# Grouping the attention blocks of a hybrid decoder step by head instead of by block pair

## The diff under test

The four score matrices of step u were the blocks 2u and 2u+1 of both heads of the pair; now they are the four blocks 4(u // 2) to 4(u // 2) + 3 of the one head u % 2. The order of the matmuls in `scores` and `values` follows: before, neighbouring matmuls alternated between head 0 and head 1, that is between the two halves of the array's rows (scores: `rows`, or `HD * p:HD * p + HD`) or of its columns (values: output partitions `HD * p:HD * p + HD`); now all matmuls of a step are of one head, and in `values` the own-block and the previous-block matmul of each block follow one another. `sample_values` is reordered in the same way, with the same matrices in each step. The first block of a head has no previous block: its part is set to NEG in steps 0 and 1 (128 columns each) where it was set in step 0 (256 columns), and the copy of ScalarE has three matrices in steps 0 and 1 where it had two in step 0 and four in step 1. With one head in a step there is one sink per partition, so VectorE's two operations with the sink become `tensor_scalar` with a per-partition scalar.

```diff
--- before.py
+++ after.py
@@ -601,13 +601,13 @@
 
             def scores(g, jj, u):
 
+                p, hh = u % 2, u // 2
                 pe.wait_ge(s_free, 17 * g + 4 * jj + u + 1)
-                for b in (2 * u, 2 * u + 1):
+                for i in range(4):
+                    b = 4 * hh + i
                     lo = BLK if b == 0 else 0
-                    for p in range(2):
-                        rows = slice(HD * p, HD * p + HD)
-                        mm = pe.matmul(s_qk[:, 2 * p + b % 2, lo:2 * BLK], qf[rows, BLK * b:BLK * b + BLK],
-                                       kd[rows, BLK * (b - 1) + lo:BLK * b + BLK], start=True, stop=True)
+                    mm = pe.matmul(s_qk[:, i, lo:2 * BLK], qf[HD * p:HD * p + HD, BLK * b:BLK * b + BLK],
+                                   kd[HD * p:HD * p + HD, BLK * (b - 1) + lo:BLK * b + BLK], start=True, stop=True)
                 mm.then_inc(s_done, 1)
 
             def turn(g, jj, u):
@@ -619,17 +619,14 @@
                 mm.then_inc(pt_done, 1)
 
             def values(g, jj, u):
-
+                p, hh = u % 2, u // 2
                 pe.wait_ge(pt_read, 17 * g + 4 * jj + u + 2)
-                for b in (2 * u, 2 * u + 1):
-                    at = BLK * (b % 4)
-                    for p in range(2):
-                        mm = pe.matmul(z_even[HD * p:HD * p + HD, 1 + u // 2, at:at + BLK], vd[:, b, :],
-                                       pc[:, 2 * p + b % 2, :], start=True, stop=(b == 0))
+                for i in range(4):
+                    b = 4 * hh + i
+                    o = z_even[HD * p:HD * p + HD, 1 + hh, BLK * i:BLK * i + BLK]
+                    mm = pe.matmul(o, vd[:, b, :], pc[:, i, :], start=True, stop=(b == 0))
                     if b > 0:
-                        for p in range(2):
-                            mm = pe.matmul(z_even[HD * p:HD * p + HD, 1 + u // 2, at:at + BLK], vd[:, b - 1, :],
-                                           pp[:, 2 * p + b % 2, :], start=False, stop=True)
+                        mm = pe.matmul(o, vd[:, b - 1, :], pp[:, i, :], start=False, stop=True)
                 mm.then_inc(pv_done, 1)
 
             def sample_scores(g):
@@ -653,14 +650,13 @@
                 pe.wait_ge(pt_read, 17 * g + 16 + 2)
                 pe.wait_ge(o_read, 9 * g + 7 + 1)
                 pe.sem_inc(pe_passed, 1)
-                for b in range(SB):
-                    bh, r = b // 4, b % 4
-                    for p in range(2):
-                        pe.matmul(z_even[HD * p:HD * p + HD, 1, 32 * b:32 * b + 32], vc[:, b, :],
-                                  pp[:, 2 * p + bh, 32 * r:32 * r + 32], start=True, stop=False)
-                    for p in range(2):
-                        mm = pe.matmul(z_even[HD * p:HD * p + HD, 1, 32 * b:32 * b + 32], vn[0:SS, b, :],
-                                       pc[0:SS, 2 * p + bh, 32 * r:32 * r + 32], start=False, stop=True)
+                for i in range(4):
+                    p, bh = i // 2, i % 2
+                    for r in range(4):
+                        b = 4 * bh + r
+                        o = z_even[HD * p:HD * p + HD, 1, 32 * b:32 * b + 32]
+                        pe.matmul(o, vc[:, b, :], pp[:, i, 32 * r:32 * r + 32], start=True, stop=False)
+                        mm = pe.matmul(o, vn[0:SS, b, :], pc[0:SS, i, 32 * r:32 * r + 32], start=False, stop=True)
                 mm.then_inc(pv_done, 1)
 
             def heads(g, jj, samples):
@@ -923,12 +919,8 @@
             def copy_prev(g, jj, u):
 
                 act.wait_ge(s_done, 17 * g + 4 * jj + u + 1)
-                if u == 0:
-                    act.activation(sc[u].rearrange("p (a b) k -> p a b k", a=2)[:, :, 1, :],
-                                   s_qk.rearrange("p (a b) k -> p a b k", a=2)[:, :, 1, 0:BLK], ACT.Copy
-                                   ).then_inc(s_copied, 1)
-                else:
-                    act.activation(sc[u], s_qk[:, :, 0:BLK], ACT.Copy).then_inc(s_copied, 1)
+                first = 1 if u // 2 == 0 else 0
+                act.activation(sc[u][:, first:4, :], s_qk[:, first:4, 0:BLK], ACT.Copy).then_inc(s_copied, 1)
 
             def exps(idx, u):
 
@@ -1405,20 +1397,18 @@
 
                 idx = 17 * g + 4 * jj + u
                 st = stats[:, 28 * u:28 * u + 28]
-                sink = cols[:, bass.ds(C_SINK + 8 * g + 2 * jj, 2)].unsqueeze(2).to_broadcast([P, 2, 2])
-                two = lambda a: st[:, a:a + 4].rearrange("p (a b) -> p a b", a=2)
-                if u == 0:
-                    link(dve.memset(sc[u].rearrange("p (a b) k -> p a b k", a=2)[:, :, 0, :], NEG))
+                sink = cols[:, bass.ds(C_SINK + 8 * g + 2 * jj + u % 2, 1)]
+                if u // 2 == 0:
+                    link(dve.memset(sc[u][:, 0, :], NEG))
                 dve.wait_ge(s_copied, idx + 1)
                 dve.sem_inc(dve_passed, 1)
                 dve.copy_predicated(sc[u], causal[:, :].unsqueeze(1).to_broadcast([P, 4, P]),
                                     s_qk[:, :, BLK:2 * BLK]).then_inc(s_free, 1)
                 dve.wait_ge(s_free, idx + 2)
                 link(dve.tensor_reduce(st[:, 0:4], sc[u], AX.X, ALU.max))
-                link(dve.scalar_tensor_tensor(out=two(0), in0=two(0), scalar=HD ** -0.5, in1=sink,
-                                              op0=ALU.mult, op1=ALU.max))
+                link(dve.tensor_scalar(st[:, 0:4], st[:, 0:4], HD ** -0.5, sink, ALU.mult, ALU.max))
                 link(dve.tensor_scalar(st[:, 4:8], st[:, 0:4], -1.0, None, ALU.mult))
-                dve.tensor_tensor(two(8), two(4), sink, ALU.add).then_inc(max_ready, 1)
+                dve.tensor_scalar(st[:, 8:12], st[:, 4:8], sink, None, ALU.add).then_inc(max_ready, 1)
 
             def normalise(idx, u):
                 st = stats[:, 28 * u:28 * u + 28]
@@ -1496,7 +1486,7 @@
                                     z_even[:, 1, 0:256].rearrange("p (b j t) -> p j b t", b=SB, j=4)
                                     ).then_inc(o_read, 1)
 
-            LINKS_J = 4 * (3 + 2 + 1) + 1
+            LINKS_J = 4 * (3 + 2 + 1) + 2
             LINKS_G = 4 * LINKS_J + 4 + 2 + 1
             LINKS0 = steps[0]
             dve.wait_ge(kv_out, 16 * 6)
```

## The computation

```python
def sink_softmax(s, mask, sink):
    s = jnp.where(mask, s, -jnp.inf)
    m = jnp.maximum(jnp.max(s, axis=-1, keepdims=True), sink)
    p = jnp.exp(s - m)
    return p / (jnp.sum(p, axis=-1, keepdims=True) + jnp.exp(sink - m))

def swa_prompt(q, k, v, sinks):
    n, t = q.shape[:2]
    nb = t // ATTN_BLOCK
    qb = q.reshape(n, nb, ATTN_BLOCK, N_KV_HEADS, GROUP, HEAD_DIM)

    def band(x):
        xb = x.reshape(n, nb, ATTN_BLOCK, N_KV_HEADS, HEAD_DIM)
        prev = jnp.pad(xb, ((0, 0), (1, 0), (0, 0), (0, 0), (0, 0)))[:, :-1]
        return jnp.concatenate([prev, xb], axis=2)

    kb, vb = band(k), band(v)
    s = jnp.einsum('bnqkgd,bnjkd->bnkgqj', qb, kb,
                   preferred_element_type=jnp.float32) * (HEAD_DIM ** -0.5)
    ...
    mask = ((diff >= 0) & (diff < WINDOW) & (kpos >= 0))[None, :, None, None]
    p = sink_softmax(s, mask, sinks.astype(jnp.float32).reshape(N_KV_HEADS, GROUP, 1, 1))
    o = jnp.einsum('bnkgqj,bnjkd->bnqkgd', p.astype(v.dtype), vb)
    return o.reshape(n, t, Q_WIDTH)

def trunk(...):
    for layer in range(DEPTH):
        u = rms_norm(h, norm_pre[layer])
        if layer < N_A_LAYERS:
            o, buf = conv_mixer(u, ...)          # input projection, GLU, depthwise conv, LayerNorm, gate, output projection
        else:
            ...                                  # k, v projected once from h; sample group: cache + 8 new rows
            z = u @ w_in_b[j]
            q, gate = jnp.split(z, 2, axis=-1)
            q = q.reshape(n, t, N_HEADS, HEAD_DIM)
            o = (attend(q, sinks[j]) * jax.nn.silu(gate)) @ w_out_b[j]
        h = h + rms_norm(o, norm_post[layer])
```

## The kernel as it stood

| what | value |
|---|---|
| time, median of 3 runs | 3287.02 us (3284.71 to 3288.86) |
| time of the profiled execution | 3287.02 us |
| its span | 3285.4 us |
| mean granted TensorE clock | 0.974 of full speed |
| PE busy | 3081.3 us (94%) |
| PEld busy (weight loads) | 2965.2 us (90%) |
| DVE busy | 1505.7 us (46%) |
| ACT busy | 850.7 us (26%) |
| POOL busy | 1551.2 us (47%) |

### One profiled run, no edit

One profiled execution on the slowest core, in us unless ns is written; L12 is line 12 of the kernel. 1 busy time (PEld: TensorE's weight loads), 2 busy tenths in 40 slices (PEclk: granted clock), 3 DMA queues, 4 the chain that ended last, 5 costly groups with the idle time before them and its releaser, 6 DMA issues.

```text
span 3285.4 us, 50429 instructions
## 1 busy us (share of the span) xinstructions
PE 3081.3 (94%) x19117; PEld 2965.2 (90%) x19117; DVE 1505.7 (46%) x1729; ACT 850.7 (26%) x1708; POOL 1551.2 (47%) x1153
## 2 busy tenths in 40 slices
PE   6999999999899999999968999999999999899995
PEld 6999999999889999999948899899899889799985
DVE  6999999999931114000092234433433442500043
ACT  5121111211221224121231223222322222422332
POOL 2778778787733334333344233333333333244475
PEclk9999999999999999999989999999999999899997
DMA  5121221211122225121273211211211211422386
GB/s 163 41 71 50 57 59 47 71 50 57 56 96 94 81 95 178 66 69 67 82 275 101 57 48 42 58 48 42 58 45 47 58 39 51 157 91 90 106 293 213
DMA packets 171678, 284.87 MB, mean 87 GB/s; under 512 B 62009, under 2 KB 72505, under 8 KB 171577
## 3 DMA queue, kind: packets, MB, share of 16 engines
q1 hardware_dynamic: 127328, 222.48, 22.3%
q10 hardware_dynamic: 41912, 52.32, 4.4%
q0 software_dynamic: 2352, 8.88, 0.7%
HBM read 218.44 MB, written 67.15 MB: 87 GB/s over the span
## 4 chain that ended last, share of the span: by engine, by line
PE 47%; issue 20%; DVE 14%; POOL 10%; ACT 5%; DMA 3%; ACTq 1%; DVEq 0%; SPq 0%; POOLq 0%
PE z_even L512 8%; PE z_even L513 8%; PE z_even L515 8%; PE z_odd L512 7%; PE z_odd L513 7%; PE z_odd L515 7%; POOL w_lo L1021 4%; DVE aux L1318 2%; DMA work<-conv_scratch 2%; ACT work L939 1%; POOL work L1102 1%; DVE work L1318 1%; DVE work L1414 1%; POOL work L1130 1%; DVE work L1417 1%
## 5 line engine op out<-in xcount | busy, mean ns | idle before, releaser
L1021 POOL TENSOR_TENSOR w_lo<-w_raw,w_hi 128x512 fp32r<-128x512 f32 x528 | 747.7, 1424 | 1372.6 <-ACT w_hi L734 1372.0
L512 PE MATMUL z_even<-u_hi,w_hi 128*128 128x364 f32 (+1 forms) x2784 | 924.8, 332 | 86.6 <-POOL u_lo L1182 33.7
L512 PE MATMUL z_odd<-u_hi,w_hi 128*128 128x364 f32 (+1 forms) x2784 | 940.8, 338 | 63.1 <-POOL w_lo L1021 63.1
L513 PE MATMUL z_odd<-u_lo,w_hi 128*128 128x364 f32 (+1 forms) x2784 | 924.3, 332 | 0.0
L513 PE MATMUL z_even<-u_lo,w_hi 128*128 128x364 f32 (+1 forms) x2784 | 920.6, 331 | 0.0
L734 ACT ACTIVATE w_hi<-w_raw 128x512 fp32r<-128x512 f32 x528 | 331.3, 630 | 1687.1 <-PE z_even L515 813.5
L515 PE MATMUL z_odd<-u_hi,w_lo 128*128 128x364 f32 (+1 forms) x2784 | 638.1, 331 | 0.0
L515 PE MATMUL z_even<-u_hi,w_lo 128*128 128x364 f32 (+1 forms) x2784 | 634.8, 329 | 0.0
L512 PEld LDWEIGHTS z_even<-u_hi,w_hi 128*128 128x128 f32 x2784 | 529.2, 190 | 105.7 <-issue 36.8
L512 PEld LDWEIGHTS z_odd<-u_hi,w_hi 128*128 128x128 f32 x2784 | 533.0, 191 | 101.1 <-POOL w_lo L1021 58.9
L513 PEld LDWEIGHTS z_odd<-u_lo,w_hi 128*128 128x128 f32 x2784 | 533.4, 192 | 0.1
(11 more groups left out here) (149 smaller groups left out, 2193.6 us busy)
## 6 DMA issues: line engine op xcount, KB each, us to landing
w_raw<-in_w SPq DMA_DIRECT2D x528, 256.0 KB, 2.6
work<-in_x SPq DMA_DIRECT2D x32, 544.0 KB, 5.2
work<-branch_scratch SPq DMA_DIRECT2D x31, 544.0 KB, 5.4
conv_scratch<-work ACTq DMA_DIRECT2D x16, 544.0 KB, 2.7
work<-conv_scratch SPq DMA_DIRECT2D x16, 544.0 KB, 3.9
resid_scratch<-work ACTq DMA_DIRECT2D x16, 544.0 KB, 5.4
branch_scratch<-work ACTq DMA_DIRECT2D x16, 512.0 KB, 2.6
branch_scratch<-work POOLq DMA_DIRECT2D x15, 544.0 KB, 3.0
```

The lines of the kernel that those rows point to most:

```text
L512: pe.matmul(o, w_hi[:, q, at:at + P], chunk(u_hi[:, k, :], c), start=(i == 0), stop=False)
L513: pe.matmul(o, w_hi[:, q, at:at + P], chunk(u_lo[:, k, :], c), start=False, stop=False)
L1021: pool.tensor_tensor(w_lo[:, q, :], w_raw[:, q, :], w_hi[:, q, :].bitcast(F32), ALU.subtract).then_inc(w_lo_ready, 1)
```

## Expected

TensorE was taken to set the pace in layer B's stage, so longer attention matmuls go onto the end. Sum: 3287 + 110 (scores and values) + 2 (sample values) - 8 (waits), about 3391 us, range 3360 to 3408.

## Measured

Slower: a run takes 2.9% more time than it did.

| | before | after |
|---|---|---|
| time, median (lowest to highest) | 3287.16 us (3284.71 to 3288.86) | 3382.52 us (3379.92 to 3384.72) |
| span of the profiled execution | 3285.4 us | 3378.6 us |
| mean granted TensorE clock | 0.974 | 0.974 |

The changed kernel is slower by a ratio of 1.0291 (95% interval 1.0277 to 1.0306), about 95 us. The first part of its page shows the same number of matmuls and more busy time for them: PE was 3081.3 us before, and is 116 us more now, while DVE, ACT and POOL stay within 6 us.

A forecast was written before the change was run, and what follows sets the result against it.

The forecast's parts named there:

- main step: In attention scores and values, half-array matmuls run two side by side at half price; one half per block loses that overlap.
- the sample values: Small sample-value matmuls in layer B's attention stage: may add 2 us.
- scores and values: Blocks of 16 head pairs: 6.9 us each one after another, 3.4 us in pairs; 110 us more in all.
- idle time given back: Waits at the transposes: slower TensorE blocks give VectorE more time, so 5 to 10 us may go, 8 in the sum.
- the rival that the forecast took most seriously: Half-array attention matmuls cost half by themselves, whatever their order; ends near 3283 us; no chance of its own given.
- VectorE's new operations: Two 128x4 operations become TENSOR_SCALARs: at most 0.76 us on each of 64 steps, on an engine with room.

The follow-up runs named there:

- run 34: Not a run label: the words are "over the whole run 34 of the 64 took about 170 ns", a count of TENSOR_SCALARs within one run.

## Review

### Why the prediction was right in its main step, and which step was mis-sized

The forecast was 3391 us, slower with a chance of 0.93, range 3360 to 3408 us; measured were 3382.5 us after 3287.2, a ratio of 1.0291 (1.0277 to 1.0306). That the sum came so close is in part luck: 17 us too little for the sample values stood against 6 us too much for scores and values, 12 us too little idle time given back, and 8 us less in projections and outside the attention that the forecast did not count.

**The main cause: each step's matmuls lost the second half of the array, which made the scores and values blocks 103.5 us longer.** The forecast priced a full-array fp32 matmul from the sums of squares (fp32 matmuls of about 364 columns on the whole array), found that the 64-row and 64-column matmuls of attention ran at half that price, and read this as two of them side by side. The runs bear it out in both directions. With the steps grouped as before and head 1's matmuls put on head 0's half (and the sample values in the order of the changed kernel), the kernel took 3381.0 us, the whole of the loss, with no change in the work of the other engines, and its scores and values blocks grew by the same 51.5 and 52.0 us. With the new grouping and the matmuls spread over both halves again it took 3294.5 us. So a half-array matmul does not cost half by itself, which was the rival that the forecast took most seriously (it would have ended near 3283 us); it is cheap while the other half has work too. The Trainium skill, TensorEngine Tiling (Array Packing), Tiling Modes, says that "Different tiles can execute LdWeights and Matmul in parallel". These traces agree: four score matmuls took 1.06 us on two halves and 1.92 us on one. Its section Theoretical Speedup gives up to 2x for a dimension of 64 or less; the blocks here gained a factor of 1.8.

**The size for scores and values was close: 110 us forecast, 103.5 measured** (51.5 and 52.0 us). The forecast halved a price of 1.8 ns per column. On one half, full scores blocks have 1024 columns and take 1.92 us; on two halves the busier half has 512, and they take 1.06 us. That is 0.86 us for 512 columns, 1.68 ns each, and about 0.2 us per block that no column explains and that stays in both forms. Every kind of scores block fits: 768 columns on one half took 1.50 us, 896 took 1.71 us, and blocks with 384 columns on each half 0.86 us. The change costs each of the 16 head pairs 1920 columns of overlap in the scores and 1920 in the values; at 1.68 ns these 61440 columns give 103.2 us. The forecast's 1.8 ns came from the length of a row of six records, 1.99 us, in which the last record counts with its full 0.47 us; the six start every 0.305 us, which is 1.68 ns per column too. (By its own 1.8 ns, 1024 columns are 1.84 us and not 1.83, and its bound for VectorE comes to 0.75 us and not 0.76; neither matters to the sum.)

**The sample values were the mis-sized step: 2 us forecast, 19 us measured.** In each of the four groups of heads they are 32 fp32 matmuls of only 32 columns, in turn with weights of 128 rows and of 8 rows. Priced by columns they are small, 32 x 1.68 = 54 ns each. The trace shows another price. On one half the two records of a matmul start 0.08 us apart, and from there it is 0.15 us to the next matmul, whose weights are of the other kind: 0.23 us per matmul. Before the change two matmuls of one kind stood together, one on each half, and such a pair took the same 0.23 to 0.24 us, again with 0.15 us to the next pair. The change took the second half away and, in the same edit, put every matmul beside one of the other kind, so 16 such stretches became 32: at full clock a block grew from 3.84 us to about 7.5, and with the clock below to 8.83 us (4.66 to 8.82 in the last group). How much of this is the lost half and how much the added changes of kind is not separated: in each kernel that was run either both are as before the change or both as after it. An estimate from these distances, for two matmuls of one kind in a row on one half (three distances of 0.08 us and one of 0.15, 16 times), is 6.2 us a block; it would give about two thirds of the growth at full clock to the half and one third to the order.

Part of the growth is the clock. Windows of the changed kernel through one such block, with the granted clock ahead of the DMA share:

```profile
2093.00:2098.00 5.00, 4.78 (x42) 3.78 (x40) 1.98 (x4) 3.12 (x4) 2.33 (x2) 1.00 0.20 52
2098.00:2099.00 1.00, 1.00 (x8) 0.83 (x8) 0.00 (x0) 0.00 (x0) 1.00 (x1) 0.64 0.08 16
2099.00:2102.00 3.00, 3.00 (x19) 2.42 (x19) 0.00 (x0) 0.00 (x0) 0.27 (x1) 0.50 0.44 173
```

4.5 us into the block, with PE busy 4.78 of 5.00 us, the granted clock goes from 1.00 (2.4 GHz) to 0.50 (1.2 GHz), and the distance from one matmul to the next from 0.23 to 0.35 us for the last 11, 1.3 us in all. Before the change three of the four blocks were over by then, and the clock fell in the idle time behind them, 5.2 to 5.4 us after the block's start. The fourth block before the change, on two halves, met the same fall 2.2 us after its start at 2830.07:

```profile
2830.00:2833.00 3.00, 2.93 (x46) 2.47 (x48) 3.00 (x2) 1.85 (x2) 1.50 (x1) 0.88 0.00 0
2833.00:2834.70 1.70, 1.70 (x20) 1.34 (x20) 1.63 (x4) 0.04 (x1) 0.00 (x0) 0.50 0.05 10
```

So the fall does not need the one half; the longer blocks after the change are still running when it comes. About 7 of the 19 us came back, since the wait behind three of these blocks, for which the trace names no releaser, went from 14.9 to 7.9 us. The forecast had read TensorE as busy 98 to 99 us of each 100. That holds for the stretches without this wait; in three of the eight from 2000 to 2800 us it was busy 93 to 95, and there a longer block does not all go onto the end.

**The waits: 8 us of gain forecast, 13.5 us measured.** VectorE's masking of the step before (it splits the transposed matrix into own-block and previous-block part) was what the transposes waited for, 13.5 us in all. With the 7 us behind the sample values, 20 us of idle time came back, where the forecast counted 8. Slower score and value blocks give VectorE that time, and after the change the transposes wait for nothing. They did so too, with VectorE's work unchanged, in the kernel with everything on one half, so it is TensorE's own lengthening that hides them, not the new grouping.

**VectorE's new operations cost nothing at the end.** The forecast allowed up to 0.76 us more for each step, from a TENSOR_SCALAR that took 562 ns on average. That mean is of two kinds and not the price of the form: over the whole run 34 of the 64 took about 170 ns and 30 about 970. The two operations with the sink went from 208 to 234 ns and from 163 to 229 ns, 0.09 us per step, on an engine that is busy for 43 us of 100 while TensorE has no idle time. On one half the kernels with the old and the new operations took 3381.0 and 3382.5 us.

**What missed in the picture, without harm to the number:** the forecast tied the overlap to neighbouring matmuls that alternate between the halves. With the old steps and the order head 0, head 0, head 1, head 1 the kernel took 3290.4 us (ratio to the kernel before 1.0008, 0.9999 to 1.0018), and the scores block kept 1.07 us. In its blocks that begin with a 128-column matmul of each head, head 1's started ahead of head 0's second matmul, though it comes later in the kernel's text. What counts in scores and values is that both halves get work within a block, not that they take turns. Nor did the PSUM banks matter to the scores on one half: with the new grouping and scores writes that turn from one bank to the other the time was 3381.5 us.

Left open: the 4 us less in the projection matmuls of the stage, and 4 us less outside it, are about as large as the spread of the runs (5 us from the fastest to the slowest after the change) and were not followed. The 19 us of the sample values are not divided between half, order and idle time by a run. Nor was it measured how many matmuls of one half may stand ahead before the other half has to wait.

### What to carry to other kernels

When a matmul uses 64 rows or 64 columns of the array, look for work for the other half within the same stretch: the price of a block is the column time of its busier half, so a split that is even in columns is what to aim for, and the order within a block of this size was nearly free here (3 us over the whole kernel) as long as its matmuls have weights of one form. Regrouping for the sake of the vector engines (one head per step, one sink per step) is paid for on TensorE if it puts a whole step on one half. For matmuls with few columns, columns do not set the price: here each stretch of neighbours with one form of weights took 0.23 us, whether it was one matmul on one half or two on two halves. Count those stretches; whether keeping matmuls of one form together pays on one half too was not measured.

### What was not expected of the hardware

Two full score matmuls of one half in a row did not hold back the other half: the block stayed at 1.07 us (1.06 with strict alternation), and the records show the second head's first matmul ahead of the first head's second. fp32 matmuls of 32 columns on one half took 0.23 us each at full clock, more than four times their column time: 0.08 us between the two records of a matmul, and 0.15 us to the next one, with weights of 8 rows after 128 or 128 after 8. The Trainium skill, TensorEngine Tiling (Array Packing), Instruction Overhead, gives about 60 cycles of overhead per matmul; at 2.4 GHz that is an estimate of 25 ns, and the measured 0.23 us is what decides here. And the granted clock fell to 0.50 in the middle of such small matmuls with TensorE busy without a gap, 4.5 us into the block on one half in all four groups, and 2.2 us into the last block of the kernel before, on two halves.
